# Eight-core hybrid decoder layer: weight loads joined in pairs from the ninth unit, cells that free by unit, rooms with an end, and attention steps gathered

## The chip, the cores and the metric

The program runs on the 8 NeuronCores of one Trainium2 chip. The metric is the device time in microseconds of the slowest core, lower is better. The kernel before takes 974.53 us as the median of three runs (972.56 to 976.72).

## What is computed

One decoder layer in float32 for 256 tokens of width 2048: two token mixers in parallel, merged by sigmoid gates, and a SwiGLU behind them. Cut to what matters:

```
xn = rmsnorm(x);  proj = xn @ w_in          # latents, keys and values, queries, gates
MLA:  q = rmsnorm(cq) @ w_uq;  k = rmsnorm(ckv) @ w_uk;  v = rmsnorm(ckv) @ w_uv
      q, k normed and roped;  o_mla = causal attention, 16 heads of 192
NSA:  compressed keys/values = gelu(blocks @ w1 + b1) @ w2 + b2
      o_nsa = sum over 3 branches (compressed, selected, window) of gate * attention
h   = x + (sig(g_mla) * (o_mla @ w_proj_mla) + sig(g_nsa) * (o_nsa @ w_proj_nsa)) @ w_out
out = h + (silu(hn @ w_gate) * (hn @ w_up)) @ w_down,   hn = rmsnorm(h)
```

## The kernel before, in words

**Split.** Each core owns 64 tokens (four groups), and each half of the output columns has one core of a group. Keys, values and latents of all 256 tokens are computed by every core, what follows them only for its own tokens. So a core reads nearly all the weights, 314 MB, once: they are the stream that everything hangs on.

**Units.** `schedule()` cuts each weight tile into units of at most 1024 columns of 128 rows (512 KB; 384 KB where a tile is 384 wide), 620 in all, in one order. Phase 0 is units 0 to 215: ten "kv" tiles (lhs `x`, 80 units) woven in groups of two with seventeen "own" tiles (lhs `xs`); the last 12 are own units. Phase 1 is units 216 to 301: per pair of MLA heads a `uk`, a `uv` and two `uq` units, woven in groups with the 54 units of the compression (lhs `fk`, `fv`, `hk`). Phase 2 is the two output projections (lhs `om`, `on`) to unit 366, then `w_out` and the feed-forward part, whose units are loaded as one megabyte.

**Kinds of unit.** A kv, `uk` or `uv` unit is multiplied in three float32r products (lines 1556 to 1558), for which ScalarE first rounds it into `whi` (`split_hi`, through line 867) and VectorE makes the rest `wlo` (line 1113). These splits run up to `AHEAD` = 6 units ahead of TensorE, in program order on either engine, each behind a wait for its load. The other units are read by TensorE straight from where they were loaded (line 1566).

**Loads and rooms.** SyncE issues the loads in unit order (line 855). `loads_of` makes one load of two neighbouring units of a tile only past the unit `late`, here the first of `w_out`. `places` gives each load the piece of SBUF that comes free earliest, in cells of 128 columns, and a wait for the last user. The rooms: a ring `raw` of 8 units (4 MB), one of 2 units at 72 KB, and 3 units at 44 KB once x has been read (`x_done`): 13 units in phases 0 and 1. Later come 5 units of `whi` and 2 at 116 KB after the last `uv` (unit 287), 2 beside these after `done_cmp_v`, 4 at 0 KB after the last MLA values, 3 beside them after `w2v`, and 3 at 32 KB after the last NSA scores. A cell is free when the last unit of its load was used.

**Attention steps.** A pair's attention is a chain over the engines: turn the keys (`turn_km`, two steps), turn the query (`turn_q`), `scores`, softmax on VectorE and ScalarE, `turn_probs`, `values`. `sc.add(unit, delay, step)` sets each on every engine behind the unit at that distance; before the change the constants MK_TURN, MQ_TURN, MQ_SCORES, D_TURN and D_VALUES scatter the steps over the units. Transposes of these phases share PSUM bank 7 (`sc.fill_banks`). `q_norm` on GpSimd rotates the query, takes the inverse root and signals `q_ready`, on which `turn_q` waits (line 1737).

```
        if v and len(out[-1]) < LOAD_UNITS and v["tile"] is u["tile"] and v["chunk"] + v["m"] == u["chunk"] and n > late and not u["alone"]:
...
    phase1 = joined(weave(mla, in_groups(cmp_units[:-TAIL]))) + cmp_units[-TAIL:]
```

## Time and profile before

| what | value |
|---|---|
| median of 3 runs | 974.53 us |
| the profiled execution | 971.99 us |
| span of its slowest core (core 4) | 970.2 us |
| spans of the eight cores | 960.2 to 970.2 us |
| PE / VectorE / ScalarE / GpSimd busy | 828.9 / 275.7 / 246.8 / 87.6 us |
| moved by the DMA engines | 314.11 MB, mean 324 GB/s |

The profile shows the slowest core. PE is TensorE's matmuls, PEld its weight loads, SPq SyncE's queue, which issues the loads. The DMA share is the mean busy share of the core's 16 DMA engines. Busy shares are averages over stages with different limits, so the tables by stretch are read first.

### The profile page before, as it was taken

Reading aid. Unit: us, or ns where it says so; the run is one execution under the profiler, and the core shown is the slowest. Engines: PE = TensorE matmul, PEld = TensorE weight load, DVE = VectorE, ACT = ScalarE, POOL = GpSimd, SP = SyncE. Lnnn points to the kernel's source line nnn. Section 1 sums busy time; section 2 is a strip of 40 time slices with the busy share of each in tenths; the row PEclk is TensorE's granted clock in tenths of the full one; section 3 lists DMA queues with packets and bytes.
Section 4 is the critical chain, followed back from the end, with each engine's and each line's share of the span. In section 5 each row is a group of like instructions: output and inputs, shape, how many; then the busy total and the mean of one; then the engine's idle time right before and its main releaser. Section 6 shows DMA issues by size and latency. Waiting matters only on the chain.

```text
span 970.2 us, 10966 instructions; the slowest of 8 cores (960.2 to 970.2 us)
## 1 busy us (share of the span) xinstructions
PE 828.9 (85%) x4186; PEld 426.9 (44%) x4186; DVE 275.7 (28%) x548; ACT 246.8 (25%) x531; POOL 87.6 (9%) x186
## 2 busy tenths in 40 slices
PE   8999999999999989999999999866666666666665
PEld 5666677666765446666444443211111111111111
DVE  5334543333233235455433321211100111111000
ACT  5523443324333234434233421110000000000000
POOL 2100011521000412312100000000000000000000
PEclk9999999999999999999999999999999999999999
DMA  8999999999999999989999999999999999999996
GB/s 269 282 327 328 316 313 295 292 340 325 329 341 328 335 328 321 290 282 309 307 347 324 336 326 348 342 335 344 349 336 341 344 346 336 341 348 340 337 345 229
DMA packets 73663, 314.11 MB, mean 324 GB/s; under 512 B 8335, under 2 KB 8591, under 8 KB 57547
## 3 DMA queue, kind: packets, MB, share of 16 engines
q1 hardware_dynamic: 73531, 312.88, 97.2%
q8 instruction: 34, 0.56, 0.2%
q10 hardware_dynamic: 80, 0.52, 0.2%
q14 instruction: 18, 0.15, 0.1%
HBM read 313.11 MB, written 0.26 MB: 323 GB/s over the span
## 4 chain that ended last, share of the span: by engine, by line
PE 53%; DMA 43%; DVE 1%; ACT 1%; SPq 1%; issue 0%; POOL 0%; DVEq 0%; ACTq 0%
DMA more_raw<-w_half 30%; PE ps L1566 23%; PE ps L1556 8%; PE ps L1558 7%; PE ps L1557 7%; DMA raw<-w_shared 3%; PE ps L1538 3%; DMA raw<-w_half 3%; DMA more_raw<-w_shared 3%; DMA whi_raw<-w_half 3%; PE ps L1684 3%; PE ps L1722 2%; PE ps L1627 0%; ACT whi L867 0%; SPq L850 0%
## 5 line engine op out<-in xcount | busy, mean ns | idle before, releaser
L1566 PE MATMUL ps<-more_raw,hS 128*64 128x512 f32 x448 | 109.7, 612 | 60.9 <-DMA more_raw<-w_half 60.9
L1556 PE MATMUL ps<-whi,xT_hi 128*128 128x384 f32 (+2 forms) x320 | 120.6, 377 | 5.9 <-DVE wlo L1113 4.8
L1558 PE MATMUL ps<-whi,xT_lo 128*128 128x384 f32 (+2 forms) x320 | 116.6, 365 | 0.0
L867 ACT ACTIVATE tmp<-ps 64x512 f32<-64x512 f32 (+2 forms) x71 | 33.4, 470 | 279.0 <-PE ps L1566 278.1
L1113 DVE TENSOR_TENSOR wlo<-raw,whi 128x1024 fp32r<-128x1024 f32 (+2 forms) x62 | 70.1, 1135 | 86.9 <-ACT whi L867 86.4
L1566 PEld LDWEIGHTS ps<-more_raw,hS 128*64 128x64 f32 x448 | 28.5, 137 | 138.5 <-DMA more_raw<-w_half 82.1
L867 ACT ACTIVATE whi<-raw 128x1024 fp32r<-128x1024 f32 (+2 forms) x62 | 59.9, 970 | 90.7 <-DMA raw<-w_shared 89.9
L1557 PE MATMUL ps<-wlo,xT_hi 128*128 128x512 f32 (+2 forms) x212 | 78.3, 369 | 0.0
L1556 PEld LDWEIGHTS ps<-whi,xT_hi 128*128 128x128 f32 x320 | 60.4, 189 | 38.0 <-issue 23.4
L1566 PE MATMUL ps<-raw,xS 128*64 128x512 f32 (+2 forms) x344 | 74.6, 552 | 0.0
L1558 PEld LDWEIGHTS ps<-whi,xT_lo 128*128 128x128 f32 x320 | 60.4, 189 | 6.4
L1113 DVE TENSOR_TENSOR more_wlo<-more_raw,whi 128x768 fp32r<-128x768 f32 (+2 forms) x34 | 36.5, 1080 | 62.4 <-ACT whi L867 62.1
L1566 PE MATMUL ps<-raw,hS 128*64 128x512 f32 x152 | 36.8, 603 | 19.7 <-DMA raw<-w_half 15.3
L867 ACT ACTIVATE whi<-more_raw 128x768 fp32r<-128x768 f32 (+2 forms) x34 | 31.9, 944 | 59.3 <-DMA more_raw<-w_shared 58.5
L1566 PE MATMUL ps<-more_raw,xS 128*64 128x512 f32 (+2 forms) x200 | 45.1, 555 | 0.0
L1557 PEld LDWEIGHTS ps<-wlo,xT_hi 128*128 128x128 f32 x212 | 40.2, 190 | 4.4
L1375 DVE TENSOR_TENSOR ff_g<-ps,tmp 64x512 f32<-64x512 f32 x11 | 7.5, 682 | 119.7 <-ACT tmp L867 119.7
L1566 PE MATMUL ps<-more_raw,fS 128*64 128x512 f32 x112 | 27.1, 603 | 15.6 <-DMA more_raw<-w_half 15.6
L1382 DVE TENSOR_TENSOR tmp<-ps,tmp 64x512 f32<-64x512 f32 x11 | 7.5, 683 | 109.7 <-ACT tmp L867 109.7
L1566 PEld LDWEIGHTS ps<-raw,xS 128*64 128x64 f32 x344 | 22.6, 136 | 35.7 <-issue 35.6
L1557 PE MATMUL ps<-more_wlo,xT_hi 128*128 128x384 f32 (+2 forms) x108 | 38.2, 354 | 0.0
L1566 PE MATMUL ps<-whi_raw,hS 128*64 128x512 f32 x104 | 25.2, 604 | 15.2 <-DMA whi_raw<-w_half 13.7
(259 smaller groups left out, 1060.7 us busy)
## 6 DMA issues: line engine op xcount, KB each, us to landing
more_raw<-w_half SPq DMA_DIRECT2D x80, 1024.0 KB, 33.2
raw<-w_shared SPq DMA_DIRECT2D x128, 512.0 KB, 10.9
more_raw<-w_shared SPq DMA_DIRECT2D x93, 512.0 KB, 12.2
raw<-w_half SPq DMA_DIRECT2D x27, 1024.0 KB, 32.7
raw<-w_shared SPq DMA_DIRECT2D x66, 384.0 KB, 10.8
whi_raw<-w_half SPq DMA_DIRECT2D x18, 1024.0 KB, 33.2
more_raw<-w_shared SPq DMA_DIRECT2D x46, 384.0 KB, 10.6
whi_raw<-w_shared SPq DMA_DIRECT2D x15, 512.0 KB, 15.0
```

The lines of the kernel that those rows point to most:

```text
L867: return nc.scalar.activation(dst, src, ACT.Copy, **kw)
L1113: nc.vector.tensor_tensor(raw_of(u, wlo), raw_of(u, raw), hi_of(u).bitcast(F32), ALU.subtract).then_inc(sem["lo"], 1)
L1375: nc.vector.tensor_tensor(ff_g[:, s["n"] % 2, :], ps[s["tile"].banks[0]][TOP, :], tmp[TOP, s["tmp"], :], ALU.add).then_inc(sem["free_dve"], 1)
L1382: nc.vector.tensor_tensor(u, ps[s["tile"].banks[0]][TOP, :], u, ALU.add)
L1538: return nc.tensor.transpose(dst, src, ident[0:rows, 0:rows])
L1556: nc.tensor.matmul(dst, x_hi, w_hi, start=first and not (shared and t), stop=False, skip_group_check=shared)
L1557: nc.tensor.matmul(dst, x_hi, w_lo, start=False, stop=False, skip_group_check=shared)
L1558: ins = nc.tensor.matmul(dst, x_lo, w_hi, start=False, stop=last, skip_group_check=shared)
L1566: ins = nc.tensor.matmul(dst, x, w_hi, start=c0 + c < 2, stop=c0 + c >= tile.chunks - 2, skip_group_check=True)
L1684: return nc.tensor.matmul(dst, l, r, skip_group_check=True, **kw)
L1722: return nc.tensor.matmul(dst, l, r, skip_group_check=True, **kw)
```

## The change

It starts joining loads at the ninth unit; lets each cell of a joined load free with its own unit; adds three rooms in phase 0, each with a unit past which it takes no load; moves three buffers (`lat_kv`, `lat_q`, `vc_in`); writes phase 1 out in slots, with the attention steps gathered at four places of a slot; gathers the NSA steps at every fourth unit; lets `turn_q` wait for the rotation only (`q_roped`); uses two banks for the transposes of both attentions, for which the values' output moves from bank 6 into bank 5 (MLA) and bank 2 (NSA), behind a wait for `o_free` ahead of `turn_probs`.

```
-ROOM_KB = (None, 72, 32, 0, 116)
+ROOM_KB = (None, 72, 32, 0, 116, 36, 56, 108)
-D_EXP = 2
+UK_LATER = 1
+CMP_A_SLOT = 5
+D_EXP = {"mla": 1, "nsa": 1}
...
@@ places
+            if k in ends and load.units[-1].pos >= ends[k]:
+                continue
...
-        for cell in took:
-            cell[0], cell[1] = load.units[-1].pos, load.units[-1]
+        end = 0
+        for u in load.units:
+            for cell in took[end // CELL:-(-(end + size(u)) // CELL)]:
+                cell[0], cell[1] = u.pos, u
+            end += size(u)
...
@@ schedule
-    sc.fill_banks = (7,)
+    sc.fill_banks = (6, 7)
...
-    phase1 = joined(weave(mla, in_groups(cmp_units[:-TAIL]))) + cmp_units[-TAIL:]
+    phase1, left, pairs = [], list(cmp_units), []
+    for slot in range(PAIRS + 2):
+        one, two = (pairs[slot - k] if 0 <= slot - k < PAIRS else None for k in (1, 2))
+        at = phase1[-1] if phase1 else None
+        if one:
+            one["flat"] = flats["v"]
+            one["turn_k"] = [sc.fill(at, 0, "turn_km", "act", pair=one, h=0)]
+        if two:
+            sc.add(at, 0, two["job"]["turn"], act=D_PT)
+        if one:
+            one["turn_k"].append(sc.fill(at, 0, "turn_km", "dve", pair=one, h=1))
+        if slot < PAIRS:
...
+            phase1 += uk.units
...
+        if one:
+            one["turn_q"] = sc.fill(phase1[-1], 0, "turn_q", "act", which="mla", p=one["p"], of=one["q_norm"], old=...)
+        if two:
+            sc.add(phase1[-1], 0, two["job"]["values"], act=D_O)
+        if slot < PAIRS:
+            pr["done_uk"] = sc.empty(uk, "done_uk", "act", later=UK_LATER, pair=pr)
+            phase1 += uv.units
+            pr["done_uv"] = sc.empty(uv, "done_uv", "dve", pair=pr)
+            pr["k_norm"] = sc.add(uk.last, UK_LATER, Step("mla_k_norm", ...), dve=1)
+        elif one:
+            phase1 += left[:2]
+            del left[:2]
+        if one:
+            one["job"] = scores("mla", one["p"], phase1[-1], 0, q=one["turn_q"], k=one["turn_k"], pair=one)
+        if slot < PAIRS:
+            phase1 += uq.units
...
+        count = CMP_A_SLOT if slot <= PAIRS else len(left)
+        phase1 += left[:count]
+        del left[:count]
...
+    for p in range(PAIRS + 1):
+        d = NSA_AT + NSA_STEP * p
+        before = jobs[-1] if p else None
+        if before and p % 2 == 0:
+            sc.add(start, d, before["turn"], act=D_PT)
+        if p < PAIRS:
+            scores("nsa", p, start, d, q=q_turns[p], k=kn_turns[p // 2], ...)
+        if before and p % 2:
+            sc.add(start, d, before["turn"], act=D_PT)
+        if p + 1 < PAIRS:
+            turn_q(p + 1, d)
+            if p % 2:
+                for br in range(2):
+                    turn_kn((p + 1) // 2, br, d)
...
+        if before:
+            sc.add(start, d + (p == PAIRS), before["values"], act=D_O)
...
-        [(3 * UNIT, (jobs[-1]["scores"], "scored")), (3 * UNIT, *x_done)],
+        [(3 * UNIT, (jobs[-1]["scores"], "scored")), (UNIT, *[(t, "filled") for t in vc_turns]), (2 * UNIT, *x_done)],
...
+        [(3 * UNIT, *x_done)],
+        [(2 * UNIT,)],
+        [(UNIT, (sc.x_means, "x_meant"))],
...
+    sc.room_ends = {5: vc_last, 6: kc_last, 7: gate_last}
-              late=wo[0].units[0])
+              late=phase0[X_PIECES])
...
-        S, TP, OP = ps[4], ps[5], ps[6][:, 0:P]
+        S, TP = ps[4], ps[5]
+        OPS = {"mla": ps[5][:, 2 * P:3 * P], "nsa": ps[2][:, P:2 * P]}
...
@@ vector, scores
                     fence()
+                    dve.wait_ge(sem["q_ready"], s.past(s["q"]["of"], "q_ready"))
@@ gpsimd, q_norm: the rotation goes first and signals q_roped
+                        rotate(rot_mla, ...).then_inc(sem["q_roped"], 1)
                         nc.gpsimd.tensor_tensor(m, m, eps[:, 0:1], ALU.add)
@@ tensor
-                    pe.wait_ge(sem["q_ready"], s.past(s["of"], "q_ready"))
+                    pe.wait_ge(sem["q_roped"], s.past(s["of"], "q_roped"))
...
                     if job["before"]:
-                        pe.wait_ge(sem["pt_out"], s.past(job["before"]["turn"], "pt_out"))
+                        pe.wait_ge(sem["o_free"], s.past(job["before"]["values"], "o_free"))
```

## Rows read from the trace of the kernel before

**Rows 1.** The page: engines' busy time, DMA rate in 40 slices, one costly group.

```profile
PE 828.9 (85%) x4186; PEld 426.9 (44%) x4186; DVE 275.7 (28%) x548; ACT 246.8 (25%) x531; POOL 87.6 (9%) x186
...
GB/s 269 282 327 328 316 313 295 292 340 325 329 341 328 335 328 321 290 282 309 307 347 324 336 326 348 342 335 344 349 336 341 344 346 336 341 348 340 337 345 229
...
L1556 PE MATMUL ps<-whi,xT_hi 128*128 128x384 f32 (+2 forms) x320 | 120.6, 377 | 5.9 <-DVE wlo L1113 4.8
```

**Rows 2.** Windows, five stretches: length; PE PEld DVE ACT POOL busy; clock, DMA share, GB/s.

```profile
60.00:340.00 280.00, 276.04 (x1381) 182.50 (x1380) 103.30 (x176) 98.27 (x166) 41.34 (x58) 1.00 0.98 321
340.00:452.00 112.00, 107.68 (x752) 69.71 (x753) 55.47 (x125) 44.22 (x130) 29.20 (x82) 0.98 0.95 305
452.00:480.00 28.00, 28.00 (x178) 16.21 (x176) 10.79 (x34) 7.78 (x27) 7.26 (x23) 1.00 0.98 310
480.00:605.00 125.00, 123.85 (x620) 54.36 (x618) 39.25 (x113) 34.91 (x105) 0.00 (x0) 1.00 1.00 335
605.00:930.00 325.00, 215.78 (x930) 61.32 (x928) 38.47 (x63) 30.73 (x63) 0.55 (x1) 0.99 1.00 342
```

**Rows 3.** Windows again, four short stretches of the first half.

```profile
150.00:175.00 25.00, 25.00 (x141) 18.51 (x138) 11.21 (x22) 10.54 (x22) 4.75 (x8) 1.00 0.89 278
275.00:300.00 25.00, 24.28 (x114) 15.41 (x113) 7.58 (x7) 9.32 (x13) 0.00 (x0) 1.00 1.00 342
350.00:365.00 15.00, 11.43 (x65) 7.01 (x66) 4.50 (x10) 4.87 (x14) 3.72 (x12) 0.89 0.96 333
425.00:440.00 15.00, 15.00 (x123) 10.31 (x120) 7.49 (x18) 6.35 (x21) 2.99 (x7) 1.00 0.82 248
```

**Rows 4.** Waits of SyncE's queue, whole span: total, times, longest.

```profile
SPq L855 <- PE ps L1566: 436.1, 311, 8.3
SPq L855 <- PE ps L1558: 192.4, 86, 4.2
```

**Rows 5.** DMA issues of three stretches (175:340, 340:470, 650:900): count, size, median us to landing.

```profile
raw<-w_shared SPq DMA_DIRECT2D x57, 512.0 KB, 11.2
...
raw<-w_shared SPq DMA_DIRECT2D x39, 512.0 KB, 7.4
...
raw<-w_half SPq DMA_DIRECT2D x18, 1024.0 KB, 33.0
```

**Rows 6.** Timeline 205 to 211 us: start, length, what, idle before and its releaser.

```profile
205.89 0.84 ACT L867 ACTIVATE whi<-raw 128x768 fp32r<-128x768 f32 x1 [5.16 <-DMA raw<-w_shared]
...
206.76 0.96 DVE L1113 TENSOR_TENSOR wlo<-raw,whi 128x768 fp32r<-128x768 f32 x1 [4.64 <-ACT whi L867]
...
210.98 0.43 PE L1538 MATMUL ps<-tables,lat_q 64*128 64x64 f32 x4 [2.14 <-DVE lat_q L1171]
```

**Rows 7.** Timeline 351 to 358 us.

```profile
351.98 1.06 ACT L867 ACTIVATE whi<-raw 128x1024 fp32r<-128x1024 f32 x1 [7.50 <-DMA raw<-w_shared]
...
352.94 0.57 ACT L867 ACTIVATE kT_m<-ps 96x512 f32<-96x512 f32 x1
...
353.57 0.86 PE L1538 MATMUL ps<-tables,km 128*96 128x128 f32 x4 [3.82 <-ACT kT_m L867]
...
354.36 3.35 PE L1566 MATMUL ps<-raw,fk 128*60 128x512 f32 x8
```

**Rows 8.** PE's timeline 388 to 400 us.

```profile
388.48 1.03 PE L1566 MATMUL ps<-more_raw,fk 128*60 128x512 f32 x4
389.43 0.44 PE L1538 MATMUL ps<-tables,probs 128*128 128x128 f32 x2
389.63 0.36 PE L1556 MATMUL ps<-whi,ckvT_hi 128*128 128x256 f32 x1
...
392.54 1.00 PE L1722 MATMUL ps<-pT,v_m 128*128 128x64 f32 x8
393.47 1.93 PE L1566 MATMUL ps<-raw,fk 128*60 128x512 f32 x8
395.33 0.38 PE L1556 MATMUL ps<-whi,ckvT_hi 128*128 128x256 f32 x1
```

More of the change, by code:

```diff
@@ L112 @@
 NSA_AT = 5
+NSA_LEAD = 3
 NSA_STEP = 4
@@ L235, in loads_of, with places @@
     return [Load(n, us) for n, us in enumerate(out)]
-def places(loads, rooms):
+def places(loads, rooms, ends):
     cells = [[[pos, None, first] for cols, pos, first in room for _ in range(cols // CELL)] for room in rooms]
+    ends = {k: u.pos for k, u in ends.items()}
     out, seen, latest = {}, set(), -1
@@ L422, in schedule @@
         sc.empty(t, "done_kc", "act", slot=slot)
+        if slot == 0:
+            kc_last = t.last
     t = kv_tile(wide(O_VC, GROUPS * DV))
@@ L431, in schedule @@
         sc.empty(t, "done_q", "own", which="nsa", p=p, gates=last)
-    nsa_q_norm = sc.add(t.last, 3, Step("q_norm", ("q_ready",), which="nsa", p=None, of=t.done))
+    nsa_q_norm = sc.add(t.last, 3, Step("q_norm", ("q_roped", "q_ready"), which="nsa", p=None, of=t.done))
     gn = sc.add(t.last, 3, Step("gn_sigmoid", ("gn_tanh", "gn_sig"), of=t.done), dve=1)
@@ L485, in attention @@
         return job
-    old = None
-    for p in range(PAIRS):
-        even, odd = (p % 2,), (1 - p % 2,)
-        uk = Tile("ckv", [("mla_w_uk", 2 * p * MLA_NOPE, 2 * MLA_NOPE)], RANK // P, 4, even)
-        uv = Tile("ckv", [("mla_w_uv", 2 * p * DV, 2 * DV)], RANK // P, 4, odd)
-        uq = Tile("cq", [("mla_w_uq", 2 * p * DK, 2 * DK)], RANK // P, 2, even)
-        mla += [uk.units, uv.units, uq.units]
-        pr = {"p": p, "before": old}
-        pr["done_uk"] = sc.empty(uk, "done_uk", "act", pair=pr)
-        pr["done_uv"] = sc.empty(uv, "done_uv", "dve", pair=pr)
-        pr["k_norm"] = sc.add(uk.last, MK_NORM, Step("mla_k_norm", ("k_rstd", "k_scaled", "k_roped"), pair=pr, shared=shared_key), dve=1)
-        pr["flat"] = flats["v"]
-        pr["turn_k"] = [sc.fill(uk.last, MK_TURN + 2 * j, "turn_km", ("act", "dve")[j], pair=pr, h=j) for j in range(2)]
-        pr["done_q"] = sc.empty(uq, "done_q", "own", which="mla", p=p, pair=pr, gates=False)
-        pr["q_norm"] = sc.add(uq.last, MQ_NORM, Step("q_norm", ("q_ready",), which="mla", p=p, of=pr["done_q"]))
-        pr["turn_q"] = sc.fill(uq.last, MQ_TURN, "turn_q", "act", which="mla", p=p, of=pr["q_norm"], old=jobs[-1] if jobs else None)
-        pr["job"] = attention("mla", p, uq.last, MQ_SCORES, q=pr["turn_q"], k=pr["turn_k"], pair=pr)
-        old = pr
-    mla_uk_last = uv.last
     cmp_units = []
@@ L532, in schedule @@
     cmp_units = cmp_units[:-6] + w2k.units + cmp_units[-6:]
-    phase1 = joined(weave(mla, in_groups(cmp_units[:-TAIL]))) + cmp_units[-TAIL:]
+    phase1, left, pairs = [], list(cmp_units), []
[10 more added lines that the diff above has]
+        if slot < PAIRS:
+            p = slot
+            even, odd = (p % 2,), (1 - p % 2,)
+            uk = Tile("ckv", [("mla_w_uk", 2 * p * MLA_NOPE, 2 * MLA_NOPE)], RANK // P, 4, even)
+            uv = Tile("ckv", [("mla_w_uv", 2 * p * DV, 2 * DV)], RANK // P, 4, odd)
+            uq = Tile("cq", [("mla_w_uq", 2 * p * DK, 2 * DK)], RANK // P, 2, even)
+            pr = {"p": p, "before": pairs[-1] if pairs else None}
+            pairs.append(pr)
+            phase1 += uk.units
+        elif slot > PAIRS:
+            phase1 += left[:1]
+            del left[:1]
+        if one:
+            one["turn_q"] = sc.fill(phase1[-1], 0, "turn_q", "act", which="mla", p=one["p"], of=one["q_norm"], old=jobs[-1] if jobs else None)
+        if two:
[4 more added lines that the diff above has]
+            pr["done_uv"] = sc.empty(uv, "done_uv", "dve", pair=pr)
+            pr["flat"] = flats["v"]
+            pr["k_norm"] = sc.add(uk.last, UK_LATER, Step("mla_k_norm", ("k_rstd", "k_scaled", "k_roped"), pair=pr, shared=shared_key), dve=1)
+        elif one:
[5 more added lines that the diff above has]
+            phase1 += uq.units
+            pr["done_q"] = sc.empty(uq, "done_q", "own", which="mla", p=p, pair=pr, gates=False)
+            pr["q_norm"] = sc.add(uq.last, MQ_NORM, Step("q_norm", ("q_roped", "q_ready"), which="mla", p=p, of=pr["done_q"]))
+        count = CMP_A_SLOT if slot <= PAIRS else len(left)
+        phase1 += left[:count]
+        del left[:count]
@@ L536, in schedule @@
+    mla_uk_last = uv.last
     post = [0]
@@ L1717, in _ @@
                     pe.wait_ge(sem["pt_out"], s.past(job["turn"], "pt_out"))
-                    if job["before"]:
-                        pe.wait_ge(sem["o_free"], s.past(job["before"]["values"], "o_free"))
                     def mm(dst, l, r, **kw):
                         return nc.tensor.matmul(dst, l, r, skip_group_check=True, **kw)
+                    OP = OPS[job["which"]]
                     if job["which"] == "mla":
```

65 lines of the change are left out of this document (36 added, 29 removed).

## The prediction, written before the changed kernel ran

> **What bounds the kernel now.** I read the windows first. From 605 us on the DMA engines are busy all the time at 342 GB/s and PE only for 216 of 325 us [rows 2]: the loads bound the kernel, and the end comes when the last byte does. From 60 to 340 us PE is busy for 276 of 280 us, in phase 1 for 108 of 112 us, yet the DMA moves only 321 and 305 GB/s there [rows 2]. What holds it back stands in the waits of SyncE's queue: 628 us in 397 waits for TensorE to free a piece of room [rows 4]. A load lands 33 us after its issue late in the kernel, 11.2 us in phase 0 and 7.4 us in phase 1 [rows 5]; where the queue is that short the DMA starves: 278 GB/s at share 0.89, 248 at 0.82 [rows 3]. So the first half is two near limits that lean on each other: the loads are at most 13 units of room ahead of PE, and PE now and then waits for a load. The end moves by what PE gains up to the place where the late rooms open (the last `uv`, near 464 us) and by what the DMA gains after it. The slices of the page show the same: dips to 278-295 in the first half, 335-349 later [rows 1].
>
> **The change part by part.** The sum is made against the profiled execution, 971.99 us, which lies 2.5 us below the median of 974.53.
>
> *Rooms in phase 0.* Room 5 adds 3 units, room 6 adds 2; room 7 has one unit of 1024 columns, while every load past the ninth unit in phase 0 is a joined one of 1536 or 2048, so nothing can go there. The 1 unit after `vc_turns` belongs to phase 1. 13 units less that one plus 5 are 17 units, 8.9 MB, 28 us at 321 GB/s where 13 are 21 us. That cures the starving near 150 us, and the lead that PE has over the loads grows by a few us. What it gives PE is the stalls that a late load causes. Near 206 us ScalarE waits 5.16 us for a load ahead of a split, VectorE stands behind it, and `lat_q` comes 2.14 us late for PE [rows 6]. Near 352 us ScalarE is again in a split's wait, 7.50 us, with the eviction of `kT_m` queued behind: PE idles 3.82 us, and the eight matmuls after it take 3.35 us where the same eight take 1.93 elsewhere [rows 7, 8], at a mean granted clock of 0.89 in that window [rows 3], a stretch at 1.2 GHz behind the idle time. PE also waits 5.9 us in all for a split [rows 1], of which I count a third, 1.9, as curable. Sum: 2.1 + 3.8 + 1.4 + 1.9 = 9.2 us. Bounds: 0 if the joined loads eat the lead, 12 with all of the 5.9. I take 9.2 because all rows name the same cause.
>
> *Joined loads.* A unit is now ready only when its neighbour has landed, 0.5 MB or 1.5 us at 342 GB/s later, and a load needs room for both: about one unit of lookahead, 1.5 us. On the other side 1 MB loads run at 342 and the mix of 480 to 605 us at 335 [rows 2], so that stretch gains 125 x (1 - 335/342) = 2.6 us. Bounds: 0 (the 0.5 MB loads of 275 to 300 us also reach 342 [rows 3]) and 2.6. I take 2.6, the whole stretch being nearer than one window. Issues: half as many of SyncE's, which waits for room, not for its own work; nothing.
>
> The Trainium skill, DMA: Bandwidth & Descriptors, section Measured (HBM→SBUF, 128 partitions, SWDGE, issued from GpSimd), asks for at least 1 MiB per DMA for three quarters of the peak and puts 1 MB at 341 GB/s. By that alone the whole first half should gain from joining, up to (341/321 - 1) of 280 us, 17 us in phase 0. The windows disagree: 0.5 MB loads reach 342 where the queue is long, so the shortfall there is room and not size.
>
> *Cells that free by unit.* They give back about half of what a pair costs in room; I count them inside the 1.5 us.
>
> *Gathered attention steps, phase 1.* A step between plain units costs a change of PE's mode. Two plain units take 1.86 us from 393.47 to 395.33, against 4 x 0.43 = 1.72 inside a row of eight, and the first product after them takes 0.22 us where the later ones take 0.12 [rows 8]; beside three-product units the steps cost nothing visible (392.54 to 393.47 for eight matmuls). So a visit is about 0.2 us. Before, a pair has six steps, each at a place of its own; in a slot there are four places, two of them between `uk`, `uv` and `uq`. Four visits x 0.2 us x 7 pairs are 5.6; I take 5. Bounds 0 and 9. `turn_q` on `q_roped` and the second bank take waits away that rows show as short; 0, their cover is the five compression units. The new waits: `o_free` ahead of `turn_probs` is a slot old, and `negmax` on VectorE waits for `q_ready`, signalled some units earlier; behind them on the engines are the splits of the next units. `values` has the `uk` unit, 2.9 us (389.63 to 392.54 [rows 8]), between it and `turn_probs`, for a ScalarE copy of about half a us. 0.
>
> *Denser MLA.* The last `uv` is unit 280 instead of 287. By unit 280 PE has done two more three-product units (2 x 2.9) and three fewer plain ones (3 x 0.93): +3.0 us at equal unit. With the DMA held 13 units ahead of PE that delays the loads by the same 3.0; against it the late rooms open 7 units earlier and the DMA runs full through 452 to 480, 310 becoming 335: -2. Net +1.
>
> *Phase 2.* Joined loads lose a unit each in the rooms of 5 and 7: 30 units, not 32. There the loads are furthest ahead, and PE is slow with NSA's steps. PE arrives some 11 us earlier too, so I count +1; bounds 0 and 4. The gathered NSA steps speed PE where it doesn't bind, unless the rooms fill: 0.
>
> *After 605 us.* The same loads as before: 0.
>
> Sum: -9.2 - 5 - 2.6 + 1.5 + 1 + 1 = -13.3. The terms with no cover of their own (the 9.2) rest on stalls that may find a second cause close behind, so I forecast -12: 960 us for such an execution, **962.5 us** as a median.
>
> **The rivals.**
>
> *Room again (no change).* Phase 1 keeps 13 units, and pairs, singles and 384-wide pairs share them. If the pieces fit badly and 2 to 3 units are lost, the loads stand 3 to 4.5 us further back when the late rooms open, and the lead won in phase 0 is gone by then. For it: only 7.4 us from issue to landing there [rows 5], no slack. Against it: PE's own gains stay. It leaves -13.3 + 4.5 + 4 (half of the 9.2) + 2.6 = -2: 972.
>
> *The engines in order wait longer (slower).* In each slot `uk` and `uv` follow each other, so two splits come together on ScalarE, and `done_uk` stands behind them, for which `uq` waits on PE. If a joined load lands late, ScalarE holds all of it. The row of such a case is 3.82 us of idle PE and 1.4 at the lower clock [rows 7]. If eight slots have 1.5 us each, 12 us are added and none of the 9.2 saved: 12 - 5 - 2.6 + 1.5 + 2 = +8: 982. It decides from the point where the lead of the landed loads is below the 1.5 us of a neighbour plus a split (2.3 us: 1.06 and 1.23). For it: the waits of 5 to 7.5 us on ScalarE [rows 6, 7]. Against it: three more units of room come before these places, and the 4.7 us between `uk` and `uq` (one `uv`, scores, turns) cover `done_uk`.
>
> The Trainium skill, TensorE: Matmul & The Clock Gate, section HAM oscillation — how this bites in real kernels, says that waits for DMA inside a matmul loop send TensorE back to its lower clock each time. This rival is where it would bite; the trace agrees at its one long wait, and by that rule each such slot would pay twice.
>
> *The steps are not what costs, the loads all are (faster).* If the DMA starves nowhere after 60 us, it moves its 280 + 112 us at 335: 280 x (1 - 321/335) + 112 x (1 - 305/335) = 22 us. It needs PE to follow, which is idle for only 4 + 4 us in those two stretches [rows 2], so the changes of mode would have to cost more than I found. It gives 22 to 25: 950.
>
> *The change doesn't do what it says.* The room of one unit is dead, as shown; that pairs aren't formed in phase 1 is excluded for `uq` and `fk`, and likely for half of the compression only, since five units a slot leave a single one. It costs part of the 2.6.
>
> **How the numbers follow.** The forecast, -6 to -18, has 0.62; the faster case 0.15; room again 0.15; slower 0.08. A measurement of this kernel tells about 0.5%, 4.9 us. Faster by more than that is the forecast and the faster case, and a little is lost at the edge: 0.77. Within: 0.15. Slower: 0.08. The range reaches from the faster case, 950, into the room case, 974, and leaves out the slower one and half of the extremes.
>
> **What would show it.** In the profile after: 1 MB loads with landing times near 15 us and over in phase 0, and over 300 GB/s in each window from 60 us; no PE idle near 208 and 350 us, clock 1.00 there; phase 1 begins up to 5 us earlier; the last `uv` near 442 to 450 instead of 464 us; from there DMA at 335 to 342. PE reaches the DMA-bound part near 593 us. Wrong would be: the SyncE waits of phase 1 longer and the rate there below 305; PE waiting for `whi` or `wlo` for more than 6 us; the start of the DMA-bound part unmoved.

## The result, and the profile after

The changed kernel takes 970.24 us as the median of 9 runs against 974.53: a ratio of 0.9941, 95% interval 0.9927 to 0.9955. The forecast was 962.5. So the change is worth 4.3 us by the medians and 5.7 us (4.4 to 7.1) by the ratio, not 12. The profiled execution took 970.94 us, with a span of 969.1 us on its slowest core (core 6). That is only 1.0 us below the profiled execution of the kernel before (971.99), so the traces show less of the gain than the medians do. In some runs, and in the experiments on all chips but one, the cores of a die are granted a lower TensorE clock than the other die's; the ratio leaves such runs out, and where it matters below I give the mean span of the four cores of one die, with that die's clock.

The page first: busy time, the rate in 40 slices, and the group whose split waits were counted.

```profile
PE 816.7 (84%) x4186; PEld 432.2 (45%) x4186; DVE 272.9 (28%) x548; ACT 245.0 (25%) x531; POOL 96.9 (10%) x186
...
GB/s 272 276 339 338 291 312 314 298 345 338 316 342 335 317 333 320 299 271 336 335 339 342 325 344 343 338 333 342 348 337 338 340 342 338 333 342 342 342 335 192
...
L1626 PE MATMUL ps<-whi,xT_hi 128*128 128x384 f32 (+2 forms) x320 | 121.3, 379 | 7.0 <-DVE wlo L1179 5.1
```

PE is busy for 12 us less with as many matmuls [rows 1]. The wait for `wlo` did not shrink, 4.8 before and 5.1 now. The dip that was in the seventeenth and eighteenth slice (290, 282) is still there (299, 271). Now the windows of [rows 2], on core 6, and two more inside phase 1:

```profile
60.00:340.00 280.00, 279.65 (x1395) 186.04 (x1394) 106.42 (x183) 96.88 (x168) 44.56 (x58) 0.99 0.98 323
340.00:452.00 112.00, 110.38 (x838) 79.38 (x838) 57.57 (x144) 49.78 (x147) 39.85 (x98) 1.00 0.96 310
452.00:480.00 28.00, 26.12 (x144) 11.60 (x140) 11.18 (x31) 5.99 (x15) 2.94 (x9) 1.00 0.99 334
480.00:605.00 125.00, 117.95 (x612) 55.98 (x610) 36.12 (x100) 32.72 (x103) 0.00 (x0) 1.00 1.00 339
605.00:930.00 325.00, 207.12 (x882) 58.12 (x884) 35.42 (x56) 28.94 (x58) 0.55 (x1) 0.99 1.00 340
375.00:400.00 25.00, 25.00 (x187) 18.68 (x184) 11.50 (x29) 10.92 (x34) 8.59 (x23) 1.00 0.95 278
400.00:425.00 25.00, 23.80 (x189) 16.27 (x188) 17.74 (x43) 12.12 (x30) 9.32 (x18) 1.00 0.89 290
```

The rows of the kernel before are those of core 4. Its core 6 had this in phase 1:

```profile
340.00:452.00 112.00, 109.56 (x765) 70.90 (x762) 57.11 (x133) 44.18 (x130) 29.17 (x82) 0.98 0.96 312
```

From 60 to 340 us PE has hardly any idle time left and the rate is 323 (321 before). In phase 1 it is 310: more than the 305 of core 4, but less than the 312 of the same core before, so the loads of phase 1 did not get faster. From 480 to 605 us it is 339 (335), and from 605 us on 340 (342). TensorE stood at its level of 2.4 GHz through phase 1 (1.00, where 0.98 was before). Inside phase 1 the rate falls to 278 and 290 with shares of 0.95 and 0.89: the starving of [rows 3] has moved, not gone.

The two stalls are cured. ScalarE and VectorE, 202 to 206 us, against [rows 6]:

```profile
203.09 0.68 ACT L933 ACTIVATE tmp<-ps,rx 64x512 f32<-64x512 f32 x1 [3.92 <-PE ps L1636]
204.98 1.58 ACT L933 ACTIVATE whi<-raw 128x768 fp32r<-128x768 f32 x2 [1.21 <-DMA raw<-w_shared]
...
203.80 0.74 DVE L1307 SCALAR_TENSOR_TENSOR lat_q<-ps,rx,tmp 64x512 f32<-64x512 f32 x1 [2.20 <-ACT tmp L933]
```

The split waits 1.21 us for its load where it waited 5.16, and `lat_q` is ready at 204.5 us. PE around the first keys' turn, against [rows 7]:

```profile
344.48 3.60 PE L1636 MATMUL ps<-raw,fk 128*60 128x512 f32 x16
347.91 1.03 PE L1636 MATMUL ps<-more_raw,fk 128*60 128x512 f32 x4
348.87 1.08 PE L1608 MATMUL ps<-tables,km 128*96 128x128 f32 x8
349.70 0.37 PE L1626 MATMUL ps<-whi,ckvT_hi 128*128 128x256 f32 x1
```

No idle time stands ahead of the turn (3.82 us before), and 16 plain matmuls take 3.60 us, 1.8 for eight, where eight took 3.35. And yet the end moved little. SyncE's waits in phase 1 (340 to 452 us) show where it went, the kernel before first, then the changed one:

```profile
SPq L855 <- PE ps L1566: 49.7, 42, 8.3
SPq L855 <- PE ps L1558: 37.3, 14, 3.6
```

```profile
SPq L921 <- PE ps L1636: 61.3, 23, 12.3
SPq L921 <- PE ps L1628: 30.9, 6, 7.7
```

The waits are fewer (29 for 56, for fewer loads) but longer, up to 12.3 us. SyncE's timeline, 374 to 395 us, shows the longest:

```profile
375.58 12.26 SPq L921 DMA_DIRECT2D raw<-w_shared  x4
389.87 2.04 SPq L921 DMA_DIRECT2D more_raw<-w_shared  x2
391.96 0.64 SPq L921 DMA_DIRECT2D raw<-w_shared  x1
```

The group from 375.58 is four issues, at 375.6, 376.1, 376.8 and 387.5 us. The last, the joined pair of `uq` units 254 and 255, waits until unit 245 is used: 10.7 us in which nothing is issued. I call lookahead the bytes between the last released unit and the end of a load, as `places` lays the loads out. Here it is 4.85 MB; the `uk` and `uv` loads ahead of this one had 6.5. The pair of 272 does the same (issued 12.8 us after the one ahead, 4.46 MB). Issues and landings of core 6, 340 to 470 us, then 650 to 900:

```profile
more_raw<-w_shared SPq DMA_DIRECT2D x15, 1024.0 KB, 10.5
raw<-w_shared SPq DMA_DIRECT2D x10, 1024.0 KB, 11.3
raw<-w_shared SPq DMA_DIRECT2D x15, 512.0 KB, 12.1
...
more_raw<-w_half SPq DMA_DIRECT2D x54, 1024.0 KB, 33.9
```

A 0.5 MB load now needs 12.1 us from issue to landing in phase 1 instead of 7.4 [rows 5], at nearly the same rate: the loads come in bunches, stand in the queue, and then there are none.

**Where the time went, by unit.** For a unit, the table gives when it landed and when TensorE had used it, the mean of cores 4 to 7 in one profiled execution each. e1 to e6 are the experiments below; all of these cores were granted 0.98 or more.

```
                     landed: 216    288    304    402    612    used: 304
before                     334.0  449.3  474.8  629.6  954.8        485.0
changed                    331.0  449.0  473.1  626.3  953.8        474.3
e2_single_p1               330.9  444.1  470.5  623.0  950.2        474.4
e1_single                  334.3  446.0  472.3  628.2  954.3        475.6
e5_attn                    335.2  445.9  472.2  627.4  953.8        476.3
e6_mem                     329.3  447.6  475.8  627.5  953.8        480.8
```

TensorE is done with unit 304 at 474.3 us instead of 485.0, the 10.7 us that the forecast promised. The loads were 3.0 us ahead at unit 216, 0.3 at unit 288, 1.7 at 304, 3.3 at 402, and 1.0 at unit 612. So two things were lost: most of TensorE's gain never reached the loads, and behind unit 402, where the forecast put "The same loads as before: 0", they took 327.5 us instead of 325.2 (326.3 instead of 323.9 on cores 0 to 3). The other four kernels of the table took 326.1 to 327.2 there, so one pair of executions does not tell whether the change costs these 2 us or the kernel before was lucky in its profiled execution; the cause stays open.

### The profile page after: what moved, and what is told of

Same layout as the page of the kernel before. It is cut to its first block, busy times and chain, and to the rows that moved or that the text cites. A ratio compares the mean times of both kernels' runs of the same rounds, so it can differ in the third digit from the quotient of the medians.

```text
span 969.1 us, 10748 instructions; the slowest of 8 cores (961.9 to 969.1 us)
## 1 busy us (share of the span) xinstructions
PE 816.7 (84%) x4186; PEld 432.2 (45%) x4186; DVE 272.9 (28%) x548; ACT 245.0 (25%) x531; POOL 96.9 (10%) x186
## 4 chain that ended last, share of the span: by engine, by line
PE 50%; DMA 43%; issue 2%; DVE 1%; ACT 1%; SPq 1%; POOLq 1%; POOL 0%; DVEq 0%; ACTq 0%
DMA more_raw<-w_half 27%; PE ps L1636 20%; DMA raw<-w_half 10%; PE ps L1626 8%; PE ps L1628 7%; PE ps L1627 7%; PE ps L1754 3%; DMA whi_raw<-w_half 3%; PE ps L1608 2%; DMA more_raw<-w_shared 2%; PE ps L1791 2%; DMA raw<-w_shared 1%; POOLq L1466 1%; SPq L916 0%; PE ps L1631 0%
## 5 line engine op out<-in xcount | busy, mean ns | idle before, releaser
L1636 PE MATMUL ps<-more_raw,hS 128*64 128x512 f32 x432 | 106.0, 612 | 59.1 <-DMA more_raw<-w_half 57.7
L1627 PE MATMUL ps<-wlo,xT_hi 128*128 128x384 f32 (+2 forms) x216 | 78.7, 364 | 0.0
L1636 PE MATMUL ps<-more_raw,xS 128*64 128x512 f32 (+2 forms) x304 | 65.6, 559 | 0.0
L1636 PE MATMUL ps<-raw,xS 128*64 128x384 f32 (+2 forms) x240 | 49.7, 545 | 0.0
L1179 DVE TENSOR_TENSOR more_wlo<-more_raw,whi 128x1024 fp32r<-128x1024 f32 (+2 forms) x32 | 34.5, 1112 | 42.6 <-ACT whi L933 42.6
L1636 PE MATMUL ps<-more_raw,fS 128*64 128x512 f32 x120 | 29.1, 603 | 16.7 <-DMA more_raw<-w_half 16.7
L933 ACT ACTIVATE whi<-more_raw 128x1024 fp32r<-128x1024 f32 (+2 forms) x32 | 29.7, 971 | 45.9 <-DMA more_raw<-w_shared 45.8
L1627 PE MATMUL ps<-more_wlo,xT_hi 128*128 128x512 f32 (+2 forms) x104 | 38.5, 371 | 0.0
L1626 PE MATMUL ps<-whi,ckvT_hi 128*128 128x256 f32 x128 | 37.1, 290 | 0.0
```

Source lines behind the costliest of these rows:

```text
L933: return nc.scalar.activation(dst, src, ACT.Copy, **kw)
L1179: nc.vector.tensor_tensor(raw_of(u, wlo), raw_of(u, raw), hi_of(u).bitcast(F32), ALU.subtract).then_inc(sem["lo"], 1)
L1626: nc.tensor.matmul(dst, x_hi, w_hi, start=first and not (shared and t), stop=False, skip_group_check=shared)
L1627: nc.tensor.matmul(dst, x_hi, w_lo, start=False, stop=False, skip_group_check=shared)
L1636: ins = nc.tensor.matmul(dst, x, w_hi, start=c0 + c < 2, stop=c0 + c >= tile.chunks - 2, skip_group_check=True)
```

## The experiments

Five chips were used. Each kernel is set against the kernel before on its own chip.

**First comparison: the parts.** Before: 1017.49 us; cores 4 to 7, at a clock of 0.99, have a mean span of 969.8 us (9 runs). For the changed kernel the dies of its own comparison at a clock of 0.995 give 964.1 (14 of them); that was another chip, so its 5.7 us below 969.8, and every figure here that is set against 964.1, crosses chips.

e2_single_p1 loads phase 1 in single units:

```
-... and n > late and not u["alone"]:
+... and n > late and not u["alone"] and not 216 <= n < 302:
```

> The changed kernel, but in phase 1 (units 216 to 301) every unit is a load of its own; phase 0 and phase 2 keep the joined loads. The release rules then let a load of units 240 to 280 be issued 6.3 MB ahead of TensorE's last use on average (6.0 at least), where the changed kernel has 5.7 (4.5). Lookahead theory (the gain of TensorE is lost because the joined loads fit badly into the 13 units of phase 1): 0.6 MB or 2 us, at the worst places 1.5 MB or 4 us, so 2 to 4 us faster than the changed kernel, ratio to before 0.990 to 0.992, and the landing of unit 304 near 470 us instead of 473 to 474. Bandwidth theory (the DMA engines' rate of 340 GB/s in all the second half is what is left, whoever is ahead by how much): no change, 0.994.

Measured: 1013.80 us (8 runs), 3.7 below before; cores 4 to 7: 962.9. Its windows on core 6, 60 to 340, 340 to 452 and 480 to 605 us, and SyncE's waits of phase 1:

```profile
60.00:340.00 280.00, 279.65 (x1404) 186.42 (x1403) 105.21 (x182) 97.88 (x175) 44.56 (x58) 1.00 0.99 326
340.00:452.00 112.00, 112.00 (x823) 79.94 (x823) 57.16 (x144) 48.37 (x142) 39.44 (x96) 0.96 0.99 314
...
480.00:605.00 125.00, 119.27 (x620) 56.55 (x618) 36.11 (x100) 33.42 (x105) 0.00 (x0) 1.00 1.00 336
```

```profile
SPq L921 <- PE ps L1628: 53.1, 15, 4.3
SPq L921 <- PE ps L1636: 30.9, 43, 2.5
```

The longest wait is 4.3 us instead of 12.3, the share 0.99 instead of 0.96, the rate 314. From unit 216 to 288 the loads take 113.2 us, with pairs 118.0 (113.6 and 121.1 on one chip, in e2_again and a_again below).

e1_single joins nothing before `w_out`, with all the rest of the change in place:

```
-              late=phase0[X_PIECES])
+              late=wo[0].units[0])
```

> The changed kernel with no joined load before w_out: only the rooms, the order of phase 1 and the gathered steps remain. Lookahead by the release rules 8.0 MB in phase 0, 6.0 in units 240 to 280, 10.2 after. Lookahead theory: phase 1 gains 0.3 MB or 1 us, the stretch from 480 to 605 us falls back from 339 to 335 GB/s, 1.5 us: within 1 us of the changed kernel, ratio 0.993 to 0.995. If joining itself is worth something through larger packets in phase 0 (0.5 MB loads of 3 KB rows are slower), it is slower than the changed kernel by 3 us or more, 0.997.

Measured: 1020.23 us (11 runs), 2.7 above before and 6.4 above e2; cores 4 to 7: 967.1, 4.2 above e2 and 2.7 below before, although TensorE is done with unit 304 9.4 us earlier than before. The table splits the 4.2: 1.9 us by unit 288, and 3.4 more from unit 304 to 402 (155.9 us against 152.5), where the rate from 480 to 605 us on core 6 is 332 against e2's 336; a little is given back behind it. Pairs in phase 0 and in phase 2 pay. In phase 0 they also fit the ending rooms better: the lookahead of units 180 to 215 is 6.9 MB with pairs and 6.1 without. That those of phase 1 cost shows in the second comparison.

e5_attn is the attention half alone: slots, gathered steps, `q_roped`, two banks; rooms, places and loads as before.

```
-                cell[0], cell[1] = u.pos, u
+                cell[0], cell[1] = load.units[-1].pos, load.units[-1]
...
-        [(3 * UNIT, *x_done)],
-        [(2 * UNIT,)],
-        [(UNIT, (sc.x_means, "x_meant"))],
...
-    sc.room_ends = {5: vc_last, 6: kc_last, 7: gate_last}
+    sc.room_ends = {}
...
-              late=phase0[X_PIECES])
+              late=wo[0].units[0])
...
```

> The attention half alone: the order of phase 1 in slots, the gathered steps, the turn of the query behind the rotation and the banks, with the loads, rooms and release of the kernel before. Lookahead 5.9 MB in phase 0, 6.1 to 6.2 in phase 1. My prediction's terms: -5 (changes of mode) and about -1 (late rooms), no part of the 9.2 us of stalls: TensorE at unit 304 some 5 us earlier than before, time ratio 0.994 to 0.996. If the stalls behind late loads move with the steps, up to 9 us earlier.

e6_mem is the other half: pairs, cells that free by unit and rooms in the kernel before, its steps untouched.

```
+ROOM_KB = (None, 72, 32, 0, 116, 36, 56, 108)
...
+                cell[0], cell[1] = u.pos, u
...
+        [(3 * UNIT, *x_done)],
+        [(2 * UNIT,)],
+        [(UNIT, (sc.x_means, "x_meant"))],
...
-              late=wo[0].units[0])
+              late=phase0[X_PIECES])
...
```

> The memory half alone on the kernel before: joined loads from the ninth unit, cells freed by unit, the rooms with an end, the moved buffers; order and attention steps as before. My prediction's terms: -9.2 (stalls) - 2.6 + 1.5 + 1: TensorE 8 to 9 us earlier at unit 304, ratio 0.990 to 0.992. Lookahead theory as the changed kernel now suggests it: phase 0 gains 3 us for TensorE (unit 216 at 338 instead of 341 us) plus the stall near 350 us, 4 us; the loads of phase 1 are 6.2 MB ahead as before, so the landings gain what TensorE gains: ratio 0.993 to 0.995.

Measured: e5 1020.18 (8 runs, 2.7 above before), cores 4 to 7 968.3; e6 1017.88 (8 runs, 0.4 above), cores 4 to 7 968.2. So the halves are worth 1.5 and 1.6 us at a clock of 0.99, and the whole, on another chip, 5.7. It looks as if each half gave the other what it lacks; with no chip that ran all three, this is not shown. On cores 0 to 3, at 0.91, e5 is 2.3 us above the kernel before and e6 1.1 below. Core 6 of e5 and of e6, 340 to 452 us:

```profile
340.00:452.00 112.00, 110.25 (x831) 78.48 (x831) 58.75 (x147) 48.68 (x144) 41.06 (x101) 1.00 0.95 316
```

```profile
340.00:452.00 112.00, 111.53 (x785) 73.37 (x783) 57.64 (x135) 43.86 (x127) 30.06 (x89) 0.98 0.94 307
```

Gathered steps alone make TensorE 8.7 us earlier at unit 304; the loads are 3.4 us earlier at unit 288, and 2.2 at 402. The memory half makes TensorE 4.2 us earlier at unit 304; its loads are 4.7 us ahead at unit 216 and 1.7 at 288. Units 216 to 288 take 118.3 us (e6) and 118.0 (changed) with pairs, 115.3 (before), 113.2 (e2), 111.7 (e1) and 110.7 (e5) with single loads. A kernel whose loads are early at unit 216 gives that lead back when the rooms of phase 0 end, so only kernels with the same phase 0 compare: the changed one with e2 (118.0 and 113.2) shows the pairs, before with e5 (115.3 and 110.7) the gathered steps. The lookahead of units 240 to 281 is 6.2 to 6.4 MB in before, e5, e6 and e2, 5.9 in e1 and 5.7 in the changed kernel, so it does not order these times by itself.

**Second comparison: a chip with less clock.** All cores are granted about 0.96. Before: 987.69. c6_single is e2 with `CMP_A_SLOT = 6` instead of 5; p3_changed leaves out the third product of `uk` and `uv`, some 15 us of TensorE in phase 1:

```
-                            ins = nc.tensor.matmul(dst, x_lo, w_hi, start=False, stop=last, ...)
+                            if lhs != "ckv":
+                                ins = nc.tensor.matmul(dst, x_lo, w_hi, start=False, stop=last, ...)
```

> The changed kernel itself, as the yardstick of the kernels beside it. Ratio to before 0.993 to 0.9955.

> The changed kernel with single loads in phase 1, now beside the changed kernel on one chip. Lookahead theory: 1.2 to 4 us faster than it (the landing of unit 288 5 us earlier in the first pair of traces, of unit 304 2.6 us), ratio to before 0.989 to 0.993. Bandwidth theory: equal within 0.5 us.

> Single loads in phase 1 and six compression units a slot instead of five, so the last uv is unit 287 and not 280. A slot then asks for 4.98 MB in about 15.1 us of TensorE, 330 GB/s, where five ask for 4.46 MB in 14.1 us, 316. If TensorE's pace sets that of the loads in phase 1 (through the rooms), the loads are 7 units (10.8 us of DMA) further when the late rooms open, for 7 us of TensorE later: 2 to 4 us faster than with five. If the loads run at their own limit in phase 1, nothing is gained, and the later opening costs up to 1 us.

> The changed kernel without the third product (low part of the latents by the high part of the weights) of uk and uv, which leaves 128 matmuls of 0.116 us out, 15 us of TensorE in phase 1; the loads are the same. If the loads of phase 1 follow TensorE (rooms), the landing of unit 288 comes 8 to 12 us earlier (the rate of phase 1 going from 305 towards 340 GB/s) and the time falls by 8 us or more. If the joined loads and the rooms hold them whatever TensorE does, or the DMA engines are at their limit, landings move by less than 3 us and the time with them.

Measured: the changed kernel (a_again) 990.78, a ratio of 1.0036 (1.0022 to 1.0050), slower than before. e2_again 988.32, 0.9998 (0.9985 to 1.0012). c6_single 985.12, 0.9962 (0.9946 to 0.9979). p3_changed 984.51, 0.9956 (0.9939 to 0.9973), 6.3 below the changed kernel. Two clear differences on one chip: single loads in phase 1 bring 2.5 us, and the sixth compression unit 3.2 more. The changed kernel here, on its slowest core:

```profile
60.00:340.00 280.00, 280.00 (x1286) 187.38 (x1285) 96.37 (x174) 88.99 (x158) 32.71 (x50) 0.90 0.91 301
340.00:452.00 112.00, 111.65 (x750) 75.43 (x749) 55.09 (x119) 46.70 (x124) 43.94 (x86) 0.92 0.90 294
480.00:605.00 125.00, 121.25 (x634) 59.65 (x634) 40.08 (x117) 34.99 (x107) 0.84 (x2) 0.98 1.00 337
```

TensorE is busy all of the 280 us, at a mean clock of 0.90. The clock of a die, as the median of the runs, is 0.961 and 0.964 before, 0.952 and 0.957 with the change. And 15 us less for TensorE move the end by 6.3: the loads follow TensorE with less than half. TensorE itself cannot use the 15 us: it is done with unit 304 at 488.5 us instead of 494.0 (cores 4 to 7), because it then waits for loads (busy for 105.5 of the 112 us of phase 1).

**Third comparison.** Before 990.89; cores 4 to 7, at 0.98, 971.1. cq_single loads the `uq` units singly and all else in pairs; p3_before is the kernel before without the third product.

```
-... and n > late and not u["alone"]:
+... and n > late and not u["alone"] and u["tile"].lhs != "cq":
```

> The changed kernel again as the yardstick of this chip: ratio to before 0.993 to 0.9955 at a full granted clock, about 1.003 where the clock is 0.95.

> The changed kernel with the two units of uq (384 columns each, 12 cells as a pair) as single loads; the pairs of 1024 columns stay. The release rules of units 225 to 290 then allow 5.5 MB at least (5.7 on average before, 4.5 at least). Theory of the odd pair (in the changed kernel's trace the uq pair of unit 254 is issued 10.7 us after the load before it, the pair of 272 12.8 us, both after a wait for a far later unit; pieces of 16, 12 and 8 cells do not fit each other): most of what single loads in phase 1 bring, 1.5 to 3 us faster than the changed kernel. If the joining of the 1024-column units is what costs, below 1 us.

> Single loads in phase 1 and six compression units a slot, beside the changed kernel. 5 us faster than it, as on the chip before (985.1 against 990.8), ratio to before 0.988 to 0.991 at full clock. If the gain there came from the low clock alone, 2 to 3 us (that of the single loads).

> The kernel before without the third product of uk and uv, 15 us of TensorE less in phase 1. It asks whether a gain of TensorE in phase 1 reaches the loads, on which my forecast rested. If it does whole: landing of unit 288 some 10 us earlier, time 8 to 12 us less than before. If the loads are near their own limit in phase 1 (from unit 216 to 288 they take 115 us, and 36 MB at 340 GB/s are 106): at most 9 us less there, then TensorE waits for loads. In the changed kernel the same cut brought 4.4 us at unit 288 and 6.3 us of time, on a chip at clock 0.95.

Measured (medians; mean of cores 4 to 7): a_third 992.95, 971.1; cq_single 998.10, 970.5; c6_again 992.73, 965.6; p3_before 988.64, 966.8. The standard error of these means is 0.3 to 0.8. At 0.98 the change is worth nothing, and on cores 0 to 3, at 0.95, it costs 1.7; c6 is worth 5.5 us on this die and 1.8 is lost in the median, which cores 0 to 3 set at a clock of 0.94. Splitting only the `uq` pairs changes 0.6 us there, which the noise covers, and costs 5.1 in the median; why it costs is open. So the theory that the `uq` pair is the one culprit falls, although the trace names it: the longest wait of SyncE in phase 1 is still 10.0 us, for 12.8 in a_third, although the lookahead of units 240 to 281 is 6.3 MB again. p3 gives the kernel before 4.3 us on this die for its 15. Core 6 of p3_before, phase 1:

```profile
340.00:452.00 112.00, 104.95 (x701) 63.94 (x703) 59.98 (x138) 49.49 (x145) 30.33 (x87) 0.97 1.00 326
```

Now TensorE is idle for 7 us and the DMA engines are busy all the time, at 326 GB/s. Units 216 to 288 take 109.9 us (cores 4 to 7), where the kernel before took 115.3 on its chip: set across chips, about 5 us seems to be all that a faster TensorE can give to the loads of phase 1. e5 and e1 are there already, with 110.7 and 111.7.

**Fourth comparison: what was open.** The questions were whether pairs or the order of the units hold phase 1 back, and what the rooms bring. Before 1016.55; cores 4 to 7 are granted 0.91 here, cores 0 to 3 0.96. c6_pairs is the changed kernel with `CMP_A_SLOT = 6`; e4_norooms is the changed kernel without the three rooms of phase 0:

```
-        [(3 * UNIT, *x_done)],
-        [(2 * UNIT,)],
-        [(UNIT, (sc.x_means, "x_meant"))],
...
-    sc.room_ends = {5: vc_last, 6: kc_last, 7: gate_last}
+    sc.room_ends = {}
```

> The changed kernel itself, as the yardstick of the three others on this chip. Both theories: 0.994 of the time before if the cores are granted the full clock (as at first: mean of an undisturbed die 964.1 us against 969.8), 1.00 if they are granted 0.975 (as in the third comparison: 971.1 against 971.1), 1.004 at 0.95.

> Six units of the compression in a slot in place of five, the loads joined as in the changed kernel. Theory 'the order of the units holds the loads back' (five plain units a slot make phase 1 denser in three-product units up to the last uv, so that TensorE releases room too slowly there): this alone gives most of what six units with single loads gave, 3 us or more below the changed kernel. Theory 'pairs want room': six units with pairs give 1 us or less, since the pair still waits for the twelve cells that come free last.

> Six units of the compression in a slot and single loads in phase 1. Both theories: the fastest of all, 4 to 6 us below the changed kernel on any chip (5.5 at a granted clock of 0.975, 5.7 at 0.95) if it holds. If at the full clock it is only 1 to 2 us below, the order of the units matters only where TensorE is slow, and single loads are what is left.

> The changed kernel without its three rooms of phase 0 (everything else stays). Theory 'the lead won in phase 0 is gone by unit 288' : the rooms keep the 208 us stall away but the landing of unit 288 moves by less than 1 us, and the whole by 0 to 1.5 us. Theory of the prediction (stalls cured by the rooms are carried to the end): 4 to 9 us slower than the changed kernel.

Measured: a_fourth 1015.61 (9 runs), c6_pairs 1013.17, c6_third 1010.19, e4_norooms 1023.41 (6 runs each). Six units a slot with pairs are worth 2.4 us, single loads 3.0 more, between what the two theories said. Order and room are not quite apart in this: with six units the pairs also fit better, a lookahead of 6.1 MB and 5.0 at the least in units 240 to 281, for 5.7 and 4.5 with five. Without the rooms the kernel is 7.8 us above the changed one and 6.9 above the one before. Core 5, 60 to 340 us, with the rooms and then without:

```profile
60.00:340.00 280.00, 280.00 (x1223) 187.38 (x1223) 94.08 (x168) 86.78 (x154) 33.04 (x50) 0.83 0.90 291
```

```profile
60.00:340.00 280.00, 280.00 (x1220) 186.76 (x1218) 94.33 (x170) 85.87 (x154) 28.33 (x50) 0.82 0.91 280
```

PE shows no idle time in either, so most of the 11 GB/s is lookahead and not a cured stall; but TensorE is also done with unit 216 at 376.3 us with the rooms and 379.7 without (cores 4 to 7), so a part is pace, some of it clock (0.83 against 0.82). By the placement, the loads of phase 0 reach 5.9 to 6.2 MB ahead of the last released unit before, 7.0 to 7.8 MB with the change, and 5.2 to 5.5 MB with its pairs and without its rooms. The rooms buy back what the pairs took, and more. With single loads and at a clock of 0.99 they bring 1.2 us (e1 967.1, e5 968.3). The room of one unit takes no load in the kernels with pairs in phase 0, as the prediction had said; in e1 it takes six.

On cores 0 to 3 of the same chip the two differ the other way, 983.8 without and 984.7 us with the rooms (medians of the die's mean), at clocks of 0.970 and 0.955.

**Fifth comparison.** Before 1013.24.

> The changed kernel without its three rooms of phase 0, once more, in the hope of cores at the full clock. Where TensorE is granted 0.91 the rooms were worth 7.5 us, where 0.96 about nothing, with the clock 0.015 lower than without them. Theory 'the rooms cure stalls, and the cure reaches the end where the clock does not fall for it': at the full clock this kernel is 3 to 8 us slower than the changed one, so no faster than the kernel before. Theory 'the lead of phase 0 is gone by unit 288': 0 to 1.5 us slower than the changed one, still 4 us faster than the kernel before.

> Six compression units a slot and single loads in phase 1, once more. If order and single loads help wherever the loads are close behind TensorE: 8 to 10 us below the kernel before at the full clock (the changed one is 5.7 below, single loads alone 6.9). If they help only a slow TensorE: 6 to 7 below.

Measured: e4_again 1021.00 (6 runs), 7.8 above before; c6_fourth 1008.49 (7 runs), 4.8 below. This chip too had no die at the full clock (0.92 and 0.96), and the changed kernel did not run on it, so what the rooms bring to pairs at the full clock stays open, as does c6 there.

## Why the prediction was right in direction and wrong in size

**"The end moves by what PE gains up to the place where the late rooms open": the step that failed.** TensorE gained the 10.7 us at unit 304; the loads did not follow. They gained 3.4 us for 8.7 of TensorE in e5, and the end 4.3 and 6.3 us for 15 in the p3 kernels. e1, with no joined load before `w_out`, has 9.4 us of TensorE and 2.7 at the end, so most of the miss is there without any pair. The runs show in place of the step that the loads of phase 1 are near a limit of their own: with TensorE out of the way they run at 326 GB/s with the DMA engines busy all the time, 5 us less for units 216 to 288. An earlier issue turned into a longer way to the landing, 12.1 us for 7.4, at 310 GB/s for 305. Between landing and use of unit 288 lay 14.6 us before (used at 463.9) and 7.1 with the change (456.1). Two limits that lean on each other share a gain; I gave all of it to the end. The lead of phase 0 went the same way: 4.7 us at unit 216 in e6, 1.7 at unit 288, where the rooms have ended.

**Joined loads, +1.5: too small for phase 1.** I wrote "about one unit of lookahead, 1.5 us". Pairs in phase 1 cost the loads 4.8 us by unit 288 (the changed kernel against e2), and the end 2.5 us on the second chip and 3.0 on the fourth. A pair needs up to 16 cells in one piece, and SyncE issues in order, so one pair without its piece holds all the loads behind it (12.3 us at the longest). The placement agrees: before, the loads of units 240 to 281 reach 6.2 MB ahead, now 5.7, and 4.5 at the least; with single loads in phase 1, 6.4 and 6.0. In phase 0 the price was hidden by the rooms: without them the changed kernel loses 7.8 us where TensorE is granted 0.91, and nothing on the die at 0.96, where the clocks differ too. I had priced the pair by the landing of its neighbour, not by the room that it waits for. That is the mechanism of the rival "room again", to which I gave 0.15; the end lies between the two. But joined loads as a whole did no worse than the forecast, which had them at -1.1: e1, without any, ends 3.0 us behind the changed kernel (967.1 and 964.1, across chips).

**Stalls, -9.2: gone, but worth less, and not by the rooms alone.** There is 1.2 us of waiting for 5.2, no idle time for 3.8, and eight matmuls in 1.8 for 3.35. But the two stalls were read on core 4 only. Core 6 of the same execution had 1.00 us in place of 2.14, and this in place of 3.82:

```profile
349.33 0.64 PE L1538 MATMUL ps<-tables,km 128*96 128x128 f32 x4 [1.97 <-ACT kT_m L867]
```

The second stall is gone in e5 too, which has none of the rooms; and e6, which has them all, brings TensorE 4.2 us at unit 304 and not 9.2. The split waits of [rows 1] did not shrink (7.0 for 5.9), so 1.9 of the 9.2 was wrong from the start. The loads of 1 MB in phase 0 land after 10.4 to 12.1 us (core 6, 175 to 340 us), about as before (11.2) and not after 15.

**Packets, -2.6.** The stretch of units 304 to 402 takes 1.6 us less (153.2 for 154.8), and e1 against e2, on one chip, 3.4. The size was right. Behind it, where the sum had 0, the same loads took 2.3 us longer in the profiled pair, for an open cause.

**Gathered steps, -5.** On TensorE they bring 8.7 us, together with the stall that they cure themselves, and 1.5 at the end (e5); which part is the change of mode is not shown. All of the forecast that belongs to the memory half, 9.2 + 2.6 - 1.5 - 1 = 9.3 us, came to 1.6 (e6).

**Denser MLA, +1.** Up to 2.4 us at a clock of 0.91: six compression units a slot take that much off (c6_pairs), a part of it by the better fit of the pairs. The waits that I had named as the sign of a wrong forecast, SyncE's in phase 1, were the ones to look at, though the sum of them (92.2 for 87.0 us) says less than the longest.

**The rule on batch size.** The Trainium skill, DMA: Bandwidth & Descriptors, section Measured (HBM→SBUF, 128 partitions, SWDGE, issued from GpSimd), wants 1 MiB per DMA. e1 against e2 agrees behind unit 304 (332 against 336 GB/s) and phase 1 disagrees (314 with 0.5 MB, 310 with 1 MB). The waits for room in phase 1 are the reason that the traces show.

**The forecast's clock.** It was made at a clock of 0.98 to 1.00. Where TensorE is granted less, the change gives little: by the median of a die's mean span, +0.2 and +1.7 us at 0.98 and 0.95 (the third comparison), +0.1 and +5.4 at 0.96 (the second), +4.3 at 0.96 and -1.0 at 0.91 (the fourth), where the full clock had -5.7, across chips. On every die between 0.95 and 0.985 the changed kernel was granted 0.005 to 0.010 less than the kernel before (medians of the runs). Over the 530 us from 60 to 590 us in which TensorE binds, that is an estimate of 3 to 5 us, out of the 6 to 11 that are missing there; the rest is open. That the denser TensorE is what lowers the clock is argued from these pairs, not shown. e4_norooms (0.970 against 0.955) speaks for it, and so does p3_changed, whose TensorE has 15 us less to do and is granted 0.961 on both dies for 0.952 and 0.957.

**A version that is mostly faster than both.** Single loads in phase 1 and six compression units a slot: 5.7, 0.2, 5.4 us below the changed kernel in three comparisons on one chip each, and 2.6, 6.4 and 4.8 below the kernel before in three of four (1.8 above in the third).

## What to carry to other kernels

Price a larger load by the piece of room that it waits for in an in-order queue, and not by the wait for its own second half: count the bytes between the last released unit and the end of each load, by stage, before and after. The count finds the tight places but does not rank kernels: with the `uq` pairs split it was back at 6.3 MB, and the end was not. Joining pays where the queue is deep (here behind unit 304) or where rooms come with it; in the stretch with the least lookahead, keep the loads small. Where loads and TensorE limit each other, expect less than half of what either gains. Ask first how fast the second one could go with the first out of the way: p3_before, which leaves a product out, put that at 5 us, where the forecast had passed on 14 us of TensorE's. Then look at the time at which each unit lands, not at TensorE's idle time. A few us won by density can be lost on a chip that grants less clock, so compare on more than one.

## What was not expected of the hardware

The granted clock fell with no idle time of TensorE. On the fourth chip core 5 is granted 0.83 over 280 us in which it is busy for 280.00; on the second chip 0.90; on the dies at the full clock 0.99 and 1.00 for the same work. It goes by the die (0.91 beside 0.96 on one chip, in all of its runs). The changed kernel's window from 150 to 175 us, on core 5 and then on core 6 of that die, against a clock of 1.00 in [rows 3]:

```profile
150.00:175.00 25.00, 25.00 (x123) 18.80 (x122) 11.24 (x29) 6.53 (x10) 5.78 (x8) 0.81 0.76 248
```

```profile
150.00:175.00 25.00, 25.00 (x122) 18.26 (x119) 11.31 (x29) 7.11 (x13) 5.81 (x8) 0.81 0.84 246
```

Both cores stand at the same 0.81 with no idle time, and other windows of this kernel there are at 0.81 again. The Trainium skill, TensorE: Matmul & The Clock Gate, section Seeing it yourself, tells of a limit on peak current that takes a whole die to 13/16 of its clock once three of its cores run dense matmuls. The value and the reach over the die agree with these rows; that such work always meets it does not, since dies of two other comparisons ran it at 0.99 and 1.00. By that rule a denser kernel would meet the limit more often, which is the way in which the changed kernel's clock moved on each die between 0.95 and 0.985.
